# Outer products of 512 columns issued as two matmuls of 256 columns on the same weights

### What is the reference?

```python
xn = rmsnorm(x, norm_w)
proj = xn @ w_in                       # q, k, v, gates, ...
# per chunk of tokens, for each head:
C_new = f_end[..., None, None] * C + jnp.einsum('bhs,bhsv,bhsd->bhvd', w_end, vc, kc)
n_new = f_end[..., None] * n + jnp.einsum('bhs,bhsd->bhd', w_end, kc)
```

### What does the change do?

Each matmul of an outer product, 512 columns wide, becomes two of 256 columns, one for each half of the bank, issued one after the other with the same weights. The start flag, which was set on the first matmul of each bank, is now set on the first half of it alone.

```diff
                         for m, (x, w) in enumerate(((WH, KWH), (WH, KWL), (WL, KWH))):
-                            last = nc.tensor.matmul(BK[mb][:, :], x[:, s, mb, :], w[:, i % 3, :], start=(i == 0 and m == 0), stop=(i == NPRE - 1 and m == 2))
+                            for half in range(2):
+                                cols = slice(half * P * NH // 2, (half + 1) * P * NH // 2)
+                                last = nc.tensor.matmul(BK[mb][:, cols], x[:, s, mb, :], w[:, i % 3, cols], start=(i == 0 and m == 0 and half == 0),
+                                                        stop=(i == NPRE - 1 and m == 2), skip_group_check=True)
```

### What does the profiler show before the change?

How to read it: one execution, slowest core, us unless ns; L and a number is a source line. 1 busy time by engine, 2 the same in 40 slices (tenths; PEclk the granted TensorE clock), 3 DMA queues, 4 the chain that set the end, 5 groups by cost and what they waited for, 6 DMA issues and landing times.

```text
span 509.9 us, 10557 instructions; the slowest of 8 cores (508.9 to 509.9 us)
## 1 busy us (share of the span) xinstructions
PE 501.1 (98%) x3816; PEld 483.3 (95%) x3816; DVE 302.4 (59%) x509; ACT 235.0 (46%) x380; POOL 48.2 (9%) x46
## 2 busy tenths in 40 slices
PE   8999999999999999999999999999999999999995
PEld 8999999999998888889999999999999999999994
DVE  3645642545798764351347666996778645657652
ACT  4556663435543223253443455445455455335452
POOL 1160000200144132000000000000010000000031
PEclk9999999999999999999999999999999999999997
DMA  7898656354653242233447554555556655574542
GB/s 200 281 293 297 221 207 197 100 160 166 206 167 125 84 165 84 82 88 116 128 107 250 163 166 129 167 163 165 166 166 201 203 176 192 179 250 166 166 126 83
DMA packets 25413, 86.05 MB, mean 169 GB/s; under 512 B 3596, under 2 KB 4500, under 8 KB 25108
## 3 DMA queue, kind: packets, MB, share of 16 engines
q1 hardware_dynamic: 22916, 77.01, 47.6%
q10 hardware_dynamic: 2304, 7.87, 4.5%
q0 software_dynamic: 144, 0.52, 0.4%
HBM read 83.26 MB, written 2.13 MB: 167 GB/s over the span
## 4 chain that ended last, share of the span: by engine, by line
PE 92%; DMA 4%; SPq 1%; DVE 1%; issue 0%; ACT 0%; DVEq 0%; POOL 0%; ACTq 0%; POOLq 0%
PE bank L1037 59%; PE bank L1025 15%; PE bank L1000 11%; PE bank L1049 2%; DMA operand_raw<-first_parts 2%; DMA operand_raw<-tiles_t 2%; SPq L298 1%; PE bank L1139 1%; PE bank L1140 1%; PE bank L1138 1%; SPq L299 1%; PE bank L1080 0%; PE bank L1120 0%; PE bank L1144 0%; PE bank L1178 0%
## 5 line engine op out<-in xcount | busy, mean ns | idle before, releaser
L616 DVE TENSOR_TENSOR operand_lo<-operand_raw,operand_hi 128x1024 fp32r<-128x1024 f32 x115 | 141.4, 1231 | 107.8 <-ACT operand_hi L415 103.4
L1037 PE MATMUL bank<-xn_hi,operand_hi 128*128 128x258 f32 (+1 forms) x640 | 183.6, 287 | 0.0
L1037 PE MATMUL bank<-xn_hi,operand_lo 128*128 128x258 f32 (+1 forms) x640 | 180.9, 283 | 0.0
L1037 PE MATMUL bank<-xn_lo,operand_hi 128*128 128x258 f32 (+1 forms) x640 | 180.1, 281 | 0.0
L415 ACT ACTIVATE operand_hi<-operand_raw 128x1024 fp32r<-128x1024 f32 x115 | 121.0, 1053 | 42.6 <-PE bank L1037 22.9
L1037 PEld LDWEIGHTS bank<-xn_hi,operand_hi 128*128 128x128 f32 x640 | 120.5, 188 | 0.7 <-issue 0.2
L1037 PEld LDWEIGHTS bank<-xn_lo,operand_hi 128*128 128x128 f32 x640 | 120.6, 188 | 0.3
L1037 PEld LDWEIGHTS bank<-xn_hi,operand_lo 128*128 128x128 f32 x640 | 120.2, 188 | 0.0
L1000 PE MATMUL bank<-wk_hi,operand_hi 128*128 128x260 f32 x224 | 63.1, 282 | 1.2 <-DVE operand_lo L942 0.7
L1000 PE MATMUL bank<-wk_hi,operand_lo 128*128 128x260 f32 x224 | 63.4, 283 | 0.0
L1000 PE MATMUL bank<-wk_lo,operand_hi 128*128 128x260 f32 x224 | 63.2, 282 | 0.0
(11 more groups left out here) (259 smaller groups left out, 577.9 us busy)
## 6 DMA issues: line engine op xcount, KB each, us to landing
operand_raw<-blocks SPq DMA_DIRECT2D x104, 512.0 KB, 3.7
token_rows<-tiles_r ACTq DMA_DIRECT2D x14, 512.0 KB, 5.6
operand_raw<-tiles_r SPq DMA_DIRECT2D x14, 512.0 KB, 3.3
operand_raw<-tiles_t SPq DMA_DIRECT2D x11, 512.0 KB, 6.8
q_and_k<-x_own SPq DMA_DIRECT2D x2, 1040.0 KB, 11.3
k_prefix<-first_parts SPq DMA_DIRECT2D x6, 260.0 KB, 6.9
operand_raw<-first_parts SPq DMA_DIRECT2D x6, 192.0 KB, 7.5
k_prefix<-first_parts SPq DMA_DIRECT2D x1, 520.0 KB, 8.9
```

The costliest lines, as they stand in the source:

```text
L616: ins = nc.vector.tensor_tensor(WL[:, j % NHL], operand(j), high, ALU.subtract)
L1037: last = nc.tensor.matmul(row_of(b, n), w[:, s, k, :], x[:, k, c0:c0 + n], start=(k == 0 and m == 0), stop=(k == KB - 1 and m == 2))
```

### What were the times without the change?

| | |
|---|---|
| median of 3 timed executions | 511.45 us (511.06 to 556.08) |
| profiled execution, its own time | 511.69 us |
| span of its slowest core (all: 508.9 to 509.9) | 509.9 us |
| granted TensorE clock, all cores | 0.994 to 0.997 |
| TensorE busy, matmuls | 501.1 us (98%), 3816 instructions |
| TensorE busy, weight loads | 483.3 us (95%), 3816 instructions |
| VectorE, ScalarE, GpSimd busy | 302.4, 235.0, 48.2 us |

### What happened to the run time?

New time over old: 1.0046, so close to no change.

The kernel with the change takes 513.66 us (513.31 to 514.78 over 6 executions), the kernel before 511.36 us (lowest 510.98, 6 executions): a ratio of 1.0046, 95% interval 1.0036 to 1.0056. That is 2.30 us more, slower beyond the uncertainty of the measurement but within 2%. (The 556.08 us among the times of before is a disturbed execution, which the comparison leaves out.)

A forecast was written before the change was run, and what follows sets the result against it. TensorE was taken to bound the kernel in the outer-product stage (76.92 us). Halves at the fold's pace add 0.6 us, at other rates 2.6 or 3.7; about 1 us more was expected, 512.4 us, range 510.9 to 515.6 us.

The forecast's parts named there:

- the loads to be made all the same: Outer products: 336 more weight loads expected, since the warm-up matmuls, all on equal weights, have one load record each.
- the second load: Outer products: the load for the second half, on weights already in use, was expected to hide, as in the dense stages.
- The prediction's way to a slower end: Outer products: second load not hidden, pair takes 228.9 ns plus 73 ns; 24.5 us more, 536 us; chance of slower 0.04.
- the term for the pair: Outer products: two halves take 2 x 115.4 = 230.8 ns where one matmul took 228.9; over 336, 0.6 us more.
- The mechanism: Outer-product stage: TensorE bounds it, no column is removed, 336 more loads are made and hide; about 1 us more.
- the nearest shape: The `fold` matmuls, 256 columns and a load each, taken as the price of a half: 2.77 / 24 = 115.4 ns.
- The rate of the keys: Alternative price for the halves, from 260-column matmuls with a load each: 2 x 118.3 = 236.6 ns per pair, 2.6 us more.

### Why the time came out 2.3 us above the kernel before

**The main cause.** Cutting each of the 336 outer-product matmuls in two doubles the hand-overs from one matmul to the next (each with a weight load of its own), and in this stage a pair takes 235.6 ns where the uncut matmul took 228.9. The stage, which TensorE runs without a pause and on which the end of the kernel hangs, went from 76.92 to 79.15 us, 2.23 of the 2.30 us measured. It is not a longer stream, for the columns are the same; no lower clock, for the granted clock is 1.00 in both; no wait for another engine, for no idle time stands before these matmuls. Whether the added start or the added load takes the time can't be told apart: no run has one without the other.

**One shape, two paces.** The kernel before has 256-column matmuls too, in `fold`, the stage that folds the values' weights in. Its timeline, TensorE alone (start us, record's us), from the start of the first group and from its later part:

```profile
230.71 0.28 PE L1049 MATMUL bank<-operand_hi,z_hi 128*128 128x256 f32 x1
230.83 0.28 PE L1049 MATMUL bank<-operand_lo,z_hi 128*128 128x256 f32 x1
230.95 0.28 PE L1049 MATMUL bank<-operand_hi,z_lo 128*128 128x256 f32 x1
...
231.89 0.28 PE L1049 MATMUL bank<-operand_lo,z_hi 128*128 128x256 f32 x1
...
232.80 0.28 PE L1049 MATMUL bank<-operand_hi,z_hi 128*128 128x256 f32 x1
```

The first starts are 0.12 us apart; the last eight distances shown take 232.80 - 231.89 = 0.91 us, 113.8 ns each with the two decimals shown (113.3 ns in the trace's own nanoseconds). The first nine distances of a group vary from 115 to 123 ns, 118 on average, and the rest are in even step at 113.3. The outer products with the change never fall into that step: they stay at 117.8 ns, 4.5 above it, while the uncut matmul stood at 228.9, 2.3 above two such steps. This puts the same distances side by side and is no second proof of the cost.

What brings the fold matmuls into step is not shown. Halves laid as two pieces of 128 columns, as the fold reads them, left the stage at 79.15 us. The two also differ in what they write: a group of the fold adds 24 matmuls into one bank, the outer products change bank after six. No run changed that; but the 258-column products of the projection add 24 into one bank as well, and they take 120.0 ns each (7.32 us for 61).

**Same weights.** The change says "on the same weights", and the prediction expected the loads to be made all the same. They were: 4152 load records, 3816 before. Nor is the repeat itself a cost: in an order in which only one load in six repeats the weights before it, the stage took the same 79.15 us.

**Loads hidden.** The prediction expected the second load to hide behind 256 columns, and it does, with little to spare: these matmuls start 118 ns apart, and in the cut at 384 and 128 columns no two loads of 128 weight columns started closer than about 0.11 us. With that cut, and the same number of matmuls, the kernel took 531.29 us, since 128 columns (57 ns) don't cover the next load. The prediction's way to a slower end, 536 us, took the 188 ns of a load's record for the time that it holds TensorE up. It doesn't: loads with records of that length start 118 ns apart in the kernel with the change.

**The step that failed** is a size, the term for the pair. The mechanism was right: TensorE bounds the stage, no column goes away, the loads are made again and stay hidden. But the prediction took the mean of the 24 `fold` matmuls, 115.4 ns, as the nearest shape, and got 0.6 us where the stage shows 2.23. That mean mixes nine distances of 118 ns with a rest in even step, and the outer products run at 117.8 throughout. The rate of the keys, the matmuls of 260 columns that the prediction worked out beside it (118.3 ns, 2.6 us), came nearer, but in part by luck: scaled to 256 columns it is 116.5 ns, which gives 1.4 us. The time forecast, 512.4 us, rounds the total up to 1 us by judgement and is 1.3 us below the measured 513.66.

The page "TensorE: Matmul & The Clock Gate" of the Trainium skill, section "Back-to-back issue gap", gives columns / 2.4 + 2.5 ns at full clock for an isolated matmul. By it each cut would cost one more 2.5 ns, an estimated 0.8 us in all. The trace has 6.6 ns per pair, and the measurement decides.

**What a hand-over costs is not fixed, and what sets it is open.** With 64 instead of 128 weight columns per load, the cut cost 4.9 ns per matmul instead of 6.6. With 32, the same program in one execution had this stage at 76.25 us on six cores and 78.32 on two, and the uncut control at 77.80: the cut was worth -1.55 us on six cores and cost 0.52 us on two. A fixed cost per matmul is refuted by that, and a cost set by the length of the load alone too. With full loads, all eight cores gave 79.15 us in each of three versions (the change, another order of its matmuls, and halves laid as two pieces of 128 columns).

The traces with 32 weight columns hold a hint. In two executions, three cores of sixteen show the third matmul of the stage 237 ns after the second, where the others have 225 or 226, and these three are the ones whose stage has the other length (78.32 for 76.25 us, and 77.62 for 77.80). So 11 ns at the start go with another pace for the whole stage. With full weights the same 11 ns, on two cores of the kernel before, change nothing: 76.92 us on all. That a hand-over depends on where the start of one matmul, the load of the next weights and the stream stand against each other fits all of this, but is an inference; no run set that position.

### What carries over to other kernels?

Where TensorE runs without a break and its loads are hidden, cutting a wide matmul into equal halves buys nothing by itself; here, with full weights, it cost 6.6 ns for each of 336 cuts. Look before cutting whether every piece still covers the load of the next weights: pieces of 128 columns did not, and cost 19 us. And when a price is taken from another stage of the same kernel, look at the distances between starts one by one before taking their mean.

### What did the runs show that was not expected?

- The same 648 matmuls, with 32 weight columns, took 76.25 us on six cores and 78.32 us on two in one execution, at granted clocks of 0.995 to 0.997. The cores had parted by 11 ns at the third matmul of the stage. With full weights the stage repeats to 0.01 us on all cores.
- Shorter loads did not make the wide matmul steadily faster: the stage took 76.92 us with 128 weight columns, 76.75 with 64, and 77.80 with 32.
- Loads of 128 weight columns did not follow each other closer than about 0.11 us, and only one was made ahead, so that a cut at 384 and 128 costs 51 ns per pair more than one at 256 and 256. With 32 weight columns per load, matmuls of 128 columns started 60 ns apart.
